# Stick-breaking attention: the causal mask added in PSUM, and 1 - s taken as a second sigmoid into the scan's buffer

**Trace summary.** How to read it: one execution, slowest core, us unless ns; L and a number is a source line. 1 busy time by engine, 2 the same in 40 slices (tenths; PEclk the granted TensorE clock), 3 DMA queues, 4 the chain that set the end, 5 groups by cost and what they waited for, 6 DMA issues and landing times. The chain is left out here.

```text
span 3676.8 us, 67694 instructions
## 1 busy us (share of the span) xinstructions
PE 3204.2 (87%) x25256; PEld 1989.8 (54%) x25256; DVE 1365.4 (37%) x3002; ACT 950.5 (26%) x1746; POOL 597.8 (16%) x1090
## 2 busy tenths in 40 slices
PE   6999987888998688799989998978889987887998
PEld 4556654555666455444455666545556654554443
DVE  3235086443224444312142350954433244442211
ACT  2012144332224333211020122433322242331110
POOL 0000000444010044400000000004440101452000
PEclk9999988999999799899989999989999997998999
DMA  5011103887120388710120011048861205995102
GB/s 175 18 36 33 50 10 105 265 287 244 38 83 1 117 278 290 249 66 16 46 96 28 28 45 44 1 129 288 284 217 33 72 1 173 295 299 186 57 29 72
DMA packets 268657, 439.67 MB, mean 120 GB/s; under 512 B 48818, under 2 KB 216403, under 8 KB 268339
## 3 DMA queue, kind: packets, MB, share of 16 engines
q1 hardware_dynamic: 205810, 239.96, 20.4%
q0 software_dynamic: 55744, 189.25, 15.6%
q10 hardware_dynamic: 6912, 7.87, 0.6%
HBM read 410.28 MB, written 26.65 MB: 119 GB/s over the span
## 5 line engine op out<-in xcount | busy, mean ns | idle before, releaser
L806 PE MATMUL ps<-W,xT 128*128 128x320 f32 (+7 forms) x5120 | 1482.9, 465 | 11.5 <-DVEq L449 11.5
L806 PEld LDWEIGHTS ps<-W,xT 128*128 128x128 f32 (+1 forms) x5120 | 856.7, 184 | 585.6 <-issue 291.5
L688 POOL DMA_DIRECT2D branch<-in_cache_sb_v_dram x480 | 258.8, 539 | 637.5 <-issue 597.3
L688 POOL DMA_DIRECT2D branch<-in_cache_fox_v_dram x480 | 258.9, 539 | 621.2 <-issue 579.6
L1468 ACT ACTIVATE branch<-ps 128x512 f32<-128x512 f32 x288 | 165.6, 595 | 386.6 <-PE ps L1051 378.2
L1051 PE MATMUL ps<-C,W 128*128 128x128 f32 x1280 | 199.4, 301 | 73.1 <-DMA W<-in_cache_fox_k_dram 26.6
L1051 PE MATMUL ps<-C,branch 128*128 128x128 f32 x1280 | 194.9, 295 | 65.7 <-DMA branch<-in_cache_sb_k_dram 18.0
L1136 PE MATMUL ps<-branch 128*8 128x64 f32 x9920 | 182.2, 234 | 55.9 <-DMA branch<-in_cache_fox_v_dram 27.6
L1073 PE MATMUL ps<-branch,work 128*32 128x512 f32 x896 | 229.9, 631 | 0.8 <-issue 0.2
L1051 PEld LDWEIGHTS ps<-C,W 128*128 128x128 f32 x1280 | 151.0, 151 | 141.0 <-issue 67.4
L1051 PEld LDWEIGHTS ps<-C,branch 128*128 128x128 f32 x1280 | 147.8, 149 | 146.3 <-issue 96.1
(11 more groups left out here) (246 smaller groups left out, 3389.1 us busy)
## 6 DMA issues: line engine op xcount, KB each, us to landing
branch<-in_cache_sb_v_dram POOLq DMA_DIRECT2D x480, 160.0 KB, 4.3
branch<-in_cache_fox_v_dram POOLq DMA_DIRECT2D x480, 160.0 KB, 4.1
W<-in_cache_sb_k_dram SPq DMA_DIRECT2D x248, 160.0 KB, 3.4
W<-in_cache_fox_k_dram SPq DMA_DIRECT2D x248, 160.0 KB
branch<-in_cache_sb_k_dram SPq DMA_DIRECT2D x240, 160.0 KB, 4.2
branch<-in_cache_fox_k_dram SPq DMA_DIRECT2D x240, 160.0 KB, 4.3
W<-in_w_in_dram SPq DMA_DIRECT2D x14, 1280.0 KB, 6.3
W<-in_w_in_dram SPq DMA_DIRECT2D x9, 1536.0 KB, 7.1
```

Source lines behind the costliest of these rows:

```text
L688: pool.dma_start(ringV[:, g % 2, p * DA:(p + 1) * DA], cache[L, bass.ds(pg, 1)].rearrange("a s h d -> s (a h d)"))\
L806: ins = pe.matmul(out, src[:, k, t * P:t * P + R], W[i % 2][:, k, a:z], start=(k == 0), stop=(k == kc - 1), **place)
```

**Old kernel.**

| what | value |
|---|---|
| time, median of 3 runs | 3673.13 us (3656.63 to 3677.41) |
| the profiled execution's own time | 3678.38 us |
| its span | 3676.8 us |
| TensorE busy | 3204.2 us (87%) |
| VectorE busy | 1365.4 us (37%) |
| ScalarE busy | 950.5 us (26%) |
| GpSimd busy | 597.8 us (16%) |

**Reference program.**

```python
def stick_breaking(q, k, v, q_pos, k_pos):
    """A[t,s] = sigmoid(z_ts) * prod_{s<j<t} (1 - sigmoid(z_tj)), s < t, in log space."""
    ...
        z = (jnp.einsum('bthd,bshd->bhts', qb, k) * scale).astype(F32)
        mask = k_pos[None, :] < pb[:, None]
        ln1m = jnp.where(mask, jax.nn.log_sigmoid(-z), 0.0)
        rc = lax.cumsum(ln1m, axis=3, reverse=True)
        excl = jnp.concatenate([rc[..., 1:], jnp.zeros_like(rc[..., :1])], axis=-1)
        a = jnp.where(mask, jnp.exp(jax.nn.log_sigmoid(z) + excl), 0.0)
        return jnp.einsum('bhts,bshd->bthd', a.astype(v.dtype), v)
```

**Change tried.** The mask is no longer a factor on the sigmoid: VectorE adds a large negative number to the masked scores of the diagonal block in PSUM, under a new semaphore that ScalarE waits for. ScalarE then takes two sigmoids of the scores, with scale -1 (that is 1 - s) into the scan's buffer, which now has two halves, and with scale 1 as before. VectorE's step that formed 1 - s is gone, and the scan runs in place. VectorE's order is now: mask of unit u+1, then the scan and the product of unit u.

```diff
@@ ScalarE
-                        act.wait_ge(att_scores[kind], u + 1)
+                        act.wait_ge(att_masked, u + 1)
                         if u >= 2:
                             act.wait_ge(att_probs[kind], u - 1)
+                        act.activation(prods[:, u % 2, SEQ - n:SEQ], bank2(2 * (u % 2), n), ACT.Sigmoid,
+                                       scale=-1.0)
                         act.activation(sig[:, u % 2, 0:n], bank2(2 * (u % 2), n), ACT.Sigmoid)\
                             .then_inc(att_first[kind], 1)
@@ VectorE
+                def hide_later(u):
+                    t, i, h = UNITS[u]
+                    dve.wait_ge(att_scores[kind], u + 1)
+                    diag = bank2(2 * (u % 2), (t + 1) * P)[:, t * P:(t + 1) * P]
+                    dve.tensor_tensor(diag, diag, const("not_before_neg"), ALU.add).then_inc(att_masked, 1)
                 def stick(u):
                     t, i, h = UNITS[u]
                     n = (t + 1) * P
-                    s = sig[:, u % 2, 0:n]
-                    r, e = rest[:, 0:n], SEQ - n
+                    s, prod = sig[:, u % 2, 0:n], prods[:, u % 2]
+                    r = prod[:, SEQ - n:SEQ][:, ::-1]
                     dve.wait_ge(att_first[kind], u + 1)
-                    link(dve.tensor_tensor(s[:, t * P:n], s[:, t * P:n], const("before"), ALU.mult))
-                    link(dve.tensor_scalar(r, s, -1.0, 1.0, ALU.mult, ALU.add))
-
-                    dve.wait_ge(att_probs[kind], u)
-                    link(dve.tensor_tensor_scan(prod[:, e:SEQ][:, ::-1], r[:, ::-1], r[:, ::-1], 1.0, ALU.mult,
-                                                ALU.bypass))
+                    link(dve.tensor_tensor_scan(r, r, r, 1.0, ALU.mult, ALU.bypass))
                     if u >= 2:
                         dve.wait_ge(att_turned[kind], u - 1)
-                    dve.tensor_tensor(att[:, u % 2, 0:n], s, prod[:, e + 1:SEQ + 1], ALU.mult)\
+                    dve.tensor_tensor(att[:, u % 2, 0:n], s, prod[:, SEQ - n + 1:SEQ + 1], ALU.mult)\
                         .then_inc(att_probs[kind], 1)
...
+                if kind == "sb":
+                    hide_later(0)
                 for u, (t, i, h) in enumerate(UNITS):
+                    if kind == "sb" and u + 1 < len(UNITS):
+                        hide_later(u + 1)
                     (stick if kind == "sb" else largest)(u)
```

More of the change, by code:

```diff
@@ L146, in tables @@
     t["own_seq"] = b[:, None] == np.arange(SEQS)[None, :]
-    t["before"] = i < j
+    t["not_before_neg"] = np.where(i >= j, NEG, 0.0)
     t["after_neg"] = np.where(i > j, NEG, 0.0)
@@ L287, in step_program @@
         att = cut(branch, at + 2 * SEQ, 2, SEQ)
-        rest = branch[:, at + 4 * SEQ:at + 5 * SEQ]
-        prod = branch[:, at + 5 * SEQ:at + 6 * SEQ + 1]
+        prods = cut(branch, at + 4 * SEQ, 2, SEQ + 1)
         qT_f, kT_f = cut(branch, 0, HA, SEQ), cut(branch, HA * SEQ, HA, SEQ)
@@ L413, in step_program @@
         att_max = sem("att_max")
+        att_masked = sem("att_masked")
         att_emptied = sem("att_emptied")
@@ L1846, in attention @@
                 if kind == "sb":
-                    link(dve.memset(prod[:, SEQ:SEQ + 1], 1.0))
+                    link(dve.memset(prods[:, :, SEQ:SEQ + 1], 1.0))
+                def hide_later(u):
[3 more added lines that the diff above has]
+                    dve.tensor_tensor(diag, diag, const("not_before_neg"), ALU.add).then_inc(att_masked, 1)
                 def stick(u):
```

**After the run.** Run time went up by 4.7%.

The changed kernel took 3855.56 us (3842.41 to 3858.55, 4 runs) against 3675.27 us before: a ratio of 1.0467, 95% interval 1.0433 to 1.0501, so about 180 us slower.

The account below looks back on a forecast made before the run. VectorE was taken to bound the stage. Added waits of 144 us (full clock) or 264 us (half), less 37 us saved, gave 107 or 227 us slower; it took 130 us, so 3803 us, range 3750 to 3875.

Parts of the forecast that it names:

- the mask moved VectorE onto TensorE's chain: Stick-breaking stage: VectorE masks unit u+1 before scanning u, so it sits through a turn and scores; 144 or 264 us.
- the step for 1 - s: VectorE's step taken away: 694 ns in a unit of 1,024 keys, 227 ns in one of 128, 37 us over 80 units.
- the pair of turn and scores: TensorE work VectorE must sit through between units: for 1,024 keys 2.8 us at full clock, about 5.5 us at half.
- 130 us for the sum: Net slowdown taken for the whole kernel, between 107 us at full clock and 227 us at half.
- what they absorb of the waits before: Some waits the stage already had are absorbed, set against more time at the lower clock; no size given.
- the forecast's own bound: VectorE's added waits for turn and scores over 80 units, hops between engines included: 144 us at full clock.
- ScalarE would hide the second sigmoid: The second sigmoid goes to ScalarE, busy less than half of the stretch, which should hide it.

**Why the prediction was right, and which term was too small.**

The prediction was 3803 us, with 3750 to 3875 as the range; 3855.56 us were measured.

- **The main cause, as forecast: the mask moved VectorE onto TensorE's chain.** VectorE now masks the scores of the next unit before it scans the present one. Those scores stand on TensorE behind the turn of the unit before, and that turn waits for VectorE's product. Product, turn, scores, mask and scan run one after the other, where turn and scores ran beside VectorE's work before. VectorE waited 232.1 us for scores in the two layers, in front of 78 of 80 masks. With the scores alone moved ahead of the turn the waits were 24.7 us and the kernel took 3658.71 us, below the 3678.45 us of the kernel before in the same comparison.
- **What was saved, as forecast:** the step for 1 - s, about 37 us over both layers, is gone from VectorE. The account of the stage closes but for small terms: 232.1 us of new waits, less 37 us for the step, less 26.8 us that VectorE had waited for the sigmoid before, is 168 us; the two stages grew by 166.2 us.
- **The term that was too small: how long VectorE waits for the pair of turn and scores.** The prediction bounded it by 144 us, all at full clock, and 264 us, all at half clock. It took 130 us for the sum, which leaves 167 us for the waits (130 and the 37 saved), after what they absorb of the waits before. The measured counterpart is 205 us: 232.1 us less the 26.8 us absorbed. The pair itself was sized nearly right: for 1,024 keys 2.8 us and 0.2 us of hops were forecast at full clock, with a wait of 3.10 us; 5.5 us and 0.2 us at half, with waits of 5.77 us. (The turn of 1.75 us in that sum ran partly at full clock; at half clock alone it takes 1.97 us.) What was underrated is the share of the stage at half clock: the mean granted clock of the stage fell from 0.87 to 0.62 of 2.4 GHz. With 0.50 and 1.00 as the two levels, that is an estimated three quarters of the stage at half clock, against a quarter before.
- **The clock's part was tried and is only partly shown.** That the order brings the clock down is shown by the reordered kernel, whose stage ran at 0.88. Which idle time does it is less clear. Turns of 1,024 keys behind 3.84 us of idle time on TensorE ran at half clock (1.97 us), but one of 896 keys behind 3.44 us took 1.08 us, near the 0.98 us of full clock. From 606 us to the end of the first layer's stage the clock stayed at 0.50, although TensorE stood idle for at most 2.24 us before any turn there. With a short useless filler on TensorE in the longest idle times the kernel took 3829.35 us, 26 us less, of which 13 us lie in the two stages, at a clock of 0.68. A longer filler gave 3874.89 us; at half clock it outlasted VectorE's work. The price of the clock stays open. An estimate from the forecast's own bound: with 144 us for the waits at full clock, up to some 88 of the 232.1 us would be the clock's.
- **That ScalarE would hide the second sigmoid** was right in the changed kernel, where the sigmoids run beside the scan. It does not hold in general: with the second sigmoid alone and the mask left in SBUF the kernel took 3694.16 us, 16 us more than before, because turn, scores and two sigmoids then outlast VectorE's work. With the mask in PSUM alone and one sigmoid it took 3875.41 us, so the mask's place and order make the loss alone.

**What to carry to other kernels.**

Before an operation is moved to another buffer, write down each engine's order and follow the ring through all of them: an early instruction of the next unit can make an engine wait for work that waits for that same engine. The operation's own 0.3 us hardly changed here; its place in VectorE's order cost some 200 us, and issuing the scores one unit earlier in TensorE's order gave all of it back and 20 us more. Busy shares do not tell whether an engine is free: ScalarE was busy for 41% of the stage (56.82 of 137.90 us), and with a second pass on it the two stages took 20 us more.

**What the runs showed that was not expected.**

- Useless products on TensorE did not slow the changed kernel when they were short: it took 3829.35 against 3855.56 us, and the two stages were 13 us shorter, with their clock at 0.68 in place of 0.62. The Trainium skill, page "TensorE: Matmul & The Clock Gate", section "Part 1: The HAM clock gate (the "warmup" mystery)", describes a matmul clock that falls when the engine idles. The trace agrees in part: a turn of 1,024 keys took 1.97 us behind 3.84 us of idle time and 1.09 us behind 0.87 us, but a turn of 896 keys took only 1.08 us behind 3.44 us.
- The clock did not come back with busy time alone: in the kernel with the long filler the trace shows TensorE busy for all of 550 to 574 us, at 0.50 to 0.54 in each 4 us.
- The reordered kernel keeps the whole change and is faster than the kernel before by 0.45% (ratio 0.9955, 0.9934 to 0.9975). VectorE's busy time in the two stages is 39.6 us less, as the change meant. The same reordering of the kernel before was not run, so what the order alone would give there is not shown.
